# The recurrence of a two-block model: level scores by blocks of 32 tokens, and another order of the products around them

## Chip, cores and metric

One NeuronCore of one Trainium2 chip runs the whole kernel in one launch. The metric is the device time of one execution in microseconds. The kernel before was run three times: median 3115.91 us, lowest 3114.61, highest 3125.12. Engines by the names of the profile: PE (TensorE; PEld is its weight loads), DVE (VectorE), ACT (ScalarE), POOL (GpSimd), SP (SyncE, which issues the weight DMAs here).

## The reference

The model has a first part (an attention block, a second attention block, two MLPs) and a second part with forgetting attention, a gated recurrence of eight heads, and a mixture of 32 experts. Only the recurrence matters here. It sees 16 meta tokens and 512 tokens; each head has 128 keys and 128 values.

```python
log_f_h = jnp.log(f_val)                    # f_val = lb + (1 - lb) * sigmoid(f_h)
k_h = 1.0 - f_val
q_hr = q_h * HGRN_K ** -0.5

def hgrn2_chunk(state, chunk):
    # S_t = diag(f_t) S_{t-1} + k_t v_t^T,  o_t = S_t^T q_t
    q, log_f, k, v = chunk
    b = jnp.cumsum(log_f, axis=1)
    o_inter = jnp.einsum('bchk,bhkv->bchv', q * jnp.exp(b), state)
    diff = b[:, :, None] - b[:, None, :]
    decay = jnp.exp(jnp.where(causal, diff, -jnp.inf))
    scores = jnp.sum(q[:, :, None] * k[:, None] * decay, axis=-1)
    o_intra = jnp.einsum('btsh,bshv->bthv', scores, v)
    b_last = b[:, -1]
    k_dec = k * jnp.exp(b_last[:, None] - b)
    new_state = jnp.exp(b_last)[..., None] * state + jnp.einsum('bshk,bshv->bhkv', k_dec, v)
    return new_state, o_inter + o_intra

o_h = rms_norm(o_h, hgrn_norm_w) * sigmoid(g_h)
```

`q_h`, `f_h`, the values and `g_h` are columns of one product of the normed hidden state with `w_in`. The result does not depend on the length of the chunks.

## The kernel before

**Products.** Activations lie feature-major: 128 features in the partitions, tokens along the free axis. A product with weights is done in three fp32r matmuls per 128x128 weight tile (high x high, high x low part of the activations, low part of the weights x high): helper `product`, lines 508 to 510. A head of the recurrence takes four products: queries (24 matmuls of 512 tokens), gates (48 of 264), values (48 of 264) and output gates (24 of 512). SP loads 1 MB of weights into `raw`; ACT copies them to `whi` (`high`, L1255); DVE forms `wlo` (`low`, L1790), and with that the slot is ready for PE (`w_split`) and `raw` is free for the next DMA. Slot 0 has queries and gates of a head, slot 1 has values and output gates. `psG` holds the products: queries or values in banks 0 and 1, gates or output gates in banks 2 and 3.

**The recurrence in levels.** Chunks are 128 tokens long, four a head. Scores inside a chunk are split by levels: at level l (0 to 6) the tokens go into blocks of 2m with m = 2^l; a query in the upper half of such a block sees the keys of the lower half. DVE writes the differences of the summed log gates to the middle of each block into `R_x[:, l, :]` (14 operations, L2326 and L2327), ACT takes the exponentials of all 7 x 512 columns at once (L1656), and DVE multiplies lower halves by the keys and upper halves by the queries (14 operations, L2339 and L2340; semaphore `r_x`). A level's scores are then one 128x128 matmul of `R_x[:, l, chunk]` with itself (L1070), and the diagonal is one of `R_k` with `R_q` (L1074). Each gives far more than its level's pairs, so DVE multiplies the eight 128x128 results, four to a PSUM bank, by constant masks (L2360) and adds them up (L2363) into `R_at`.

**States.** PE transposes the values (L1044, L1045) and the decayed keys `R_kd` (L1050, L1051) into `psG`; ACT copies them out as `R_vt` and `R_kt`; PE forms the four updates (L1059); DVE chains them to the states `R_S` (L2350, L2352). The output of chunk c is a matmul with the state (L1087) and one with `R_at` (L1089), in bank 3 of `psA`. ACT squares it (L1672), PE sums the squares over the partitions (L1095), ACT takes the root as Ln and Exp (L1676, L1677), DVE refines it (`newton`) and writes `C_oh`.

**Order of a head on PE**, written out by hand in `hgrn_head`: transposes of the values, of `R_kd`, updates; scores of chunk 0; queries of the next head; scores of chunk 1; gates of the next head; outputs of chunk 0; scores of chunk 2; outputs of chunk 1; scores of chunk 3; outputs of chunks 2 and 3; values of the next head; norm sum; output gates of the next head. The scores of a chunk wait for DVE to have read the banks of the chunk before (`r_A`). The order on ACT and DVE is fixed in the same way: each runs its list in program order and waits on semaphores. On DVE a head is: `R_kd`, `R_qb`, levels, `R_g`, states, masks and sums of four chunks, low part of slot 1, `gates` of the next head (from the log gates to the differences), newton and output, low part of slot 0. The eight heads are written as head 0, a hardware loop over heads 1 to 5 or 6, and the rest.

## Time and profile before

| | us |
|---|---|
| median of three runs | 3115.91 |
| the profiled execution | 3106.95 |
| its span | 3105.1 |
| PE busy | 2737.2 |
| DVE busy | 1442.4 |
| ACT busy | 917.4 |
| recurrence, first scan of R_b to that of the last head | 1831.7 to 2189.2 |
| one head | 51.5 |

The profile is of one execution. Busy time is the union of an engine's instructions; matmuls overlap in their pipeline, so a recorded duration (0.275 us for a pass of 128 columns) is longer than the distance from one start to the next (0.11). An f32 matmul shows as two records, a load and a pass each. The granted clock is given as a share of 2.4 GHz: 0.50 is 1.2 GHz.

### The profile page before, as it was taken

What the parts mean: (1) busy time and instruction counts of PE and PEld (TensorE: products, weight loads), DVE (VectorE), ACT (ScalarE), POOL (GpSimd) and SP (SyncE); (2) the same over time, 40 slices, a digit from 0 to 9 for tenths busy, and PEclk for the clock granted to TensorE, in tenths of its full rate; (3) what the DMA queues carried; (4) which work ended last, traced back from release to release, by engine and by line L of the source; (5) the groups of instructions that cost most, each with busy time, mean ns of one, the idle gap of its engine ahead of it and who ended that gap; (6) DMA issues with size and microseconds to landing.
All of it is one profiled execution on the core that took longest, in us unless ns stands there. A gap on an engine that the chain in (4) does not pass through costs nothing. (4 is left out here: it accounts for less than half of the span.)

```text
span 3105.1 us, 40079 instructions
## 1 busy us (share of the span) xinstructions
PE 2737.2 (88%) x15970; PEld 2170.2 (70%) x15970; DVE 1442.4 (46%) x2226; ACT 917.4 (30%) x1395; POOL 60.8 (2%) x168
## 2 busy tenths in 40 slices
PE   7999999999978987999997988888688879999994
PEld 6888789999957874788876767777566654544441
DVE  4222235545686766555555557777722332212112
ACT  3333332222343433222233433333322311111111
POOL 0101100000000000000000000000000000000001
PEclk9999899999988987999998978888798889999997
DMA  2001112222210110322221101111122439999995
GB/s 107 28 34 39 43 53 83 96 93 81 95 54 29 41 41 28 107 86 103 84 79 41 55 14 41 41 41 37 37 71 71 166 126 406 423 423 423 422 422 208
DMA packets 55969, 378.20 MB, mean 122 GB/s; under 512 B 6448, under 2 KB 6464, under 8 KB 13888
## 3 DMA queue, kind: packets, MB, share of 16 engines
q1 hardware_dynamic: 51552, 361.10, 30.1%
q0 software_dynamic: 4320, 15.73, 1.3%
q8 instruction: 70, 1.15, 0.1%
q14 instruction: 27, 0.22, 0.0%
HBM read 365.80 MB, written 11.01 MB: 121 GB/s over the span
## 5 line engine op out<-in xcount | busy, mean ns | idle before, releaser
L508 PE MATMUL psG<-xhi,whi 128*128 128x264 f32 (+1 forms) x1352 | 474.4, 351 | 66.7 <-DVE wlo L1790 37.4
L509 PE MATMUL psG<-xlo,whi 128*128 128x264 f32 (+1 forms) x1352 | 459.2, 340 | 0.0
L510 PE MATMUL psG<-xhi,wlo 128*128 128x264 f32 (+1 forms) x1352 | 456.3, 338 | 0.0
L1790 DVE TENSOR_TENSOR wlo<-raw,whi 128x2048 fp32r<-128x2048 f32 (+2 forms) x144 | 311.3, 2168 | 82.6 <-ACT whi L1255 82.4
L508 PEld LDWEIGHTS psG<-xhi,whi 128*128 128x128 f32 x1352 | 274.3, 203 | 107.1 <-issue 36.5
L1255 ACT ACTIVATE whi<-raw 128x2048 fp32r<-128x2048 f32 (+2 forms) x144 | 259.7, 1809 | 264.4 <-PE psG L510 142.3
L509 PEld LDWEIGHTS psG<-xlo,whi 128*128 128x128 f32 x1352 | 274.3, 203 | 24.7 <-issue 3.1
L510 PEld LDWEIGHTS psG<-xhi,wlo 128*128 128x128 f32 x1352 | 272.5, 202 | 23.1
L2568 DVE SCALAR_TENSOR_TENSOR E_s<-psA,E_l 128x512 f32<-128x512 f32 x17 | 11.8, 691 | 371.3 <-ACT E_l L1541 371.3
L1190 PE MATMUL psA<-E_rawF,E_xg 128*64 128x512 f32 x816 | 178.0, 592 | 0.8 <-DVE E_xg L2547 0.8
L1935 DVE TENSOR_TENSOR h<-h,psG 128x512 f32<-128x512 f32 (+1 forms) x152 | 102.1, 690 | 101.0 <-PE psG L510 100.5
L1190 PEld LDWEIGHTS psA<-E_rawF,E_xg 128*64 128x64 f32 x816 | 58.3, 137 | 117.1 <-issue 116.1
L1175 PEld LDWEIGHTS psG<-E_S,E_v 128*128 128x128 f32 x1088 | 124.5, 194 | 22.2 <-issue 22.2
L795 PE MATMUL psG<-xhi,whi 128*128 128x264 f32 (+1 forms) x400 | 127.3, 318 | 14.0 <-DVE C_hold L1846 10.3
L1175 PE MATMUL psG<-E_S,E_v 128*128 128x128 f32 x1088 | 127.7, 279 | 9.0 <-DVE E_S L2540 9.0
L1212 PE MATMUL psG<-E_rawB,E_hg 128*64 128x512 f32 x544 | 122.9, 605 | 11.7 <-ACT E_hg L1756 11.7
L1363 ACT ACTIVATE M_t<-M_r 128x528 f32<-128x528 f32 (+1 forms) x64 | 40.9, 639 | 294.1 <-DVE M_r L1963 294.1
L508 PE MATMUL psG<-M_hi,whi 128*128 128x264 f32 (+1 forms) x384 | 123.5, 322 | 0.0
L508 PE MATMUL psA<-M_hi,whi 128*128 128x264 f32 (+1 forms) x384 | 123.5, 322 | 0.0
L509 PE MATMUL psA<-xlo,whi 128*128 128x264 f32 (+1 forms) x384 | 123.3, 321 | 0.0
L509 PE MATMUL psG<-M_lo,whi 128*128 128x264 f32 (+1 forms) x384 | 123.2, 321 | 0.0
L510 PE MATMUL psG<-M_hi,wlo 128*128 128x264 f32 (+1 forms) x384 | 123.2, 321 | 0.0
(433 smaller groups left out, 5367.3 us busy)
## 6 DMA issues: line engine op xcount, KB each, us to landing
E_rawF<-in_w_moe SPq DMA_DIRECT2D x102, 1024.0 KB, 21.7
E_rawB<-in_w_moe SPq DMA_DIRECT2D x68, 1024.0 KB, 18.0
raw<-in_w_mlp SPq DMA_DIRECT2D x64, 1024.0 KB, 4.9
E_rawD<-in_w_moe SPq DMA_DIRECT2D x34, 1024.0 KB, 24.5
raw<-in_w_c_h SPq DMA_DIRECT2D x16, 1024.0 KB, 4.8
y_rows<-E_y POOLq DMA_DIRECT2D x17, 512.0 KB, 8.1
raw<-in_w_a_qkv SPq DMA_DIRECT2D x8, 1024.0 KB, 4.9
raw<-in_w_b_kv SPq DMA_DIRECT2D x8, 1024.0 KB, 4.9
```

The source lines that it names most:

```text
L508: pe.matmul(out, whi[:, wslot, wt], xh[:, k, lo:hi], start=(k == 0), stop=False)
L509: pe.matmul(out, whi[:, wslot, wt], xl[:, k, lo:hi], start=False, stop=False)
L510: mm = pe.matmul(out, wlo[:, wslot, wt], xh[:, k, lo:hi], start=False, stop=(k == ks - 1))
L795: pe.matmul(out, whi[:, wslot, wt], xhi[:, k, lo:hi], start=(k == 0), stop=False, skip_group_check=True)
L1175: mm = pe.matmul(psG[:, 2 + c // 4, (c % 4) * P:(c % 4 + 1) * P], E_v[:, t, c * P:(c + 1) * P], E_S[:, t, :], start=(c % 4 == 0 and t == 0 ...
L1190: mm = pe.matmul(psA[at, half, :], E_xg[:, k, at], raw_slot(p, j)[:, kk * D + half * EFF:kk * D + (half + 1) * EFF], start=(k == 0), stop= ...
L1212: mm = pe.matmul(psG[at, half, :], E_hg[:, k, at], raw_slot(p, j)[:, kk * D + half * 512:kk * D + (half + 1) * 512], start=(k == 0), stop= ...
L1255: act.activation(whi[:, s, 0:tiles * P], raw[:, s, 0:tiles * P], ACT.Copy).then_inc(w_high[s], 1)
L1363: act.activation(M_t[:, j, 0:tok], M_r[:, j, 0:tok], ACT.Square).then_inc(m_t, 1)
L1790: dve.tensor_tensor(wlo[:, s, 0:tiles * P], raw[:, s, 0:tiles * P], whi[:, s, 0:tiles * P].bitcast(F32), ALU.subtract).then_inc(w_split[s], 1)
L1935: dve.tensor_tensor(hm, hm, src, ALU.add).then_inc(r_add, 1)
L2568: dve.scalar_tensor_tensor(out=E_s[:, :], in0=psA[:, 0, :], scalar=0.0, in1=E_l[:, :], op0=ALU.min, op1=ALU.subtract).then_inc(e_min, 1)
```

## The change

For the scores of a chunk, `chunk_scores` splits the 128 tokens into four blocks of 32. Levels 0 to 4 and the diagonal are matmuls of a block of 32 tokens with itself: 32 columns of weights, 32 moving columns, the output in the block's own 32 partitions, which is the array's column group b. They are issued level by level, the four blocks in turn. Level 5 is two matmuls of 32x32 (lower 32 tokens of each half against the upper 32), level 6 one of 64x64; neither has a pair that does not belong, so they need no mask. A chunk's results take 256 columns of PSUM, two chunks fill a bank, all four chunks are scored one after the other into banks 0 and 1 without a wait for DVE.

DVE masks the six 32-wide planes of two chunks at a time (128x384), adds them into `R_t` (64 columns), and then moves levels 5 and 6 from PSUM and the four diagonal blocks from `R_t` to their places in `R_at` (seven copies). `R_at` is set to zero once, and `R_mask` is cut from the constant masks by eight copies, both ahead of the first head. Semaphore `r_A` is gone; `r_sc` counts two and `r_at` one a head.

On PE the next head's gates product stands directly behind the scores, then all outputs, then its queries, the norm sum, its values and its output gates; before, the queries stood behind the scores of chunk 0, the gates behind those of chunk 1, the values ahead of the norm sum. On ACT the value copy `R_v` moves behind the decays and the exponentials of `R_x`; the Square comes ahead of the gates' sigmoid, and the copy of the queries behind the gates' logarithm.

```diff
@@ -211,7 +211,8 @@
...
-    R_m = sb("R_m", [P, LEVELS + 1, P], ctx=ph)
+    R_m = sb("R_m", [P, 2, 2, 6, 32], ctx=ph)
+    R_mask = sb("R_mask", [P, 6, 32], ctx=ph)
...
@@ -1021,12 +1022,14 @@
         over()
-        def head_queries(n):
+        def head_gates(n, first=False):
             pe.wait_ge(w_split[0], use("c_h", n, 0) + 1)
+            if not first:
+                pe.wait_ge(r_gm, n)
+            product(1, 0, KC, xhi, xlo, T)
+        def head_queries():
             product(0, 0, 0, xhi[:, :, META:], xlo[:, :, META:], SEQ)
-        def head_gates():
-            product(1, 0, KC, xhi, xlo, T)
         def head_values(n):
             pe.wait_ge(w_split[1], use("c_h", n, 1) + 1)
...
@@ -1036,6 +1039,30 @@
         def head_output_gates(n):
             pe.wait_ge(r_fm, n + 1)
             product(1, 1, KC, xhi[:, :, META:], xlo[:, :, META:], SEQ)
+        def chunk_scores(j):
+            bank, at = j // 2, (j % 2) * 8 * 32
+            def tokens(lo, hi):
+                return slice(j * P + lo, j * P + hi)
+            for l in range(6):
+                for b in range(4):
+                    own, to = tokens(32 * b, 32 * b + 32), slice(32 * b, 32 * b + 32)
+                    out = psA[to, bank, at + 32 * l:at + 32 * l + 32]
+                    start = l == 0 and j % 2 == 0
+                    if l < 5:
+                        pe.matmul(out, R_x[:, l, own], R_x[:, l, own], start=start, stop=False, skip_group_check=True)
+                    else:
+                        pe.matmul(out, R_k[:, META + own.start:META + own.stop], R_q[:, own], start=start, stop=False,
+                                  skip_group_check=True)
+            for b in range(2):
+                pe.matmul(psA[32 * b:32 * b + 32, bank, at + 192:at + 224], R_x[:, 5, tokens(64 * b, 64 * b + 32)],
+                          R_x[:, 5, tokens(64 * b + 32, 64 * b + 64)], start=False, stop=False, skip_group_check=True)
+            return pe.matmul(psA[64:P, bank, at + 192:at + 256], R_x[:, 6, tokens(0, 64)], R_x[:, 6, tokens(64, P)],
+                             start=False, stop=True, skip_group_check=True)
         def hgrn_head(n, first=False, more=True):
@@ -1060,43 +1087,28 @@
                                skip_group_check=True)
             mm.then_inc(r_U, 1)
             pe.wait_ge(r_x, n + 1)
...
+            for bank in range(2):
+                chunk_scores(2 * bank)
+                chunk_scores(2 * bank + 1).then_inc(r_sc, 1)
+            if more:
+                head_gates(n + 1)
+            pe.wait_ge(r_S, n + 1)
+            pe.wait_ge(r_at, n + 1)
+            for c in range(4):
+                t = slice(c * P, (c + 1) * P)
+                pe.matmul(psA[:, 3, t], R_S[:, c, :], R_qb[:, t], start=(c == 0), stop=False, skip_group_check=True)
+                mm = pe.matmul(psA[:, 3, t], R_vt[:, c + 1, :], R_at[:, c, :], start=False, stop=(c == 3),
+                               skip_group_check=True)
             mm.then_inc(r_o, 1)
             if more:
-                head_values(n + 1)
+                head_queries()
             pe.wait_ge(r_sq, n + 1)
             pe.matmul(psA[:, 2, :], ones, R_sq[:, :], start=True, stop=True).then_inc(r_ss, 1)
             if more:
+                head_values(n + 1)
                 head_output_gates(n + 1)
-        head_queries(0)
-        head_gates()
+        head_gates(0, True)
+        head_queries()
         head_values(0)
         head_output_gates(0)
         hgrn_head(0, True)
@@ -1622,12 +1634,8 @@
         def gates_log(n):
-            act.wait_ge(g_done, G0 + GC + 12 + 4 * n + 2)
+            act.wait_ge(g_done, G0 + GC + 12 + 4 * n + 1)
             softplus_log(fold2(R_l[:, :]), psG[:, 2:4, 0:TH]).then_inc(r_fl, 1)
...
@@ -1637,23 +1645,27 @@
             act.wait_ge(r_fv, n + 1)
             act.activation(R_s[:, :], R_s[:, :], ACT.Ln).then_inc(r_lf, 1)
+        def queries(n):
+            act.wait_ge(g_done, G0 + GC + 12 + 4 * n + 2)
+            act.activation(R_q[:, :], psG[:, 0, :], ACT.Copy, scale=P ** -0.5).then_inc(r_q, 1)
         def hgrn_head(n, block1, block0):
             g = GC + 12 + 4 * n
-            act.wait_ge(g_done, G0 + g + 3)
-            act.activation(fold2(R_v[:, :]), psG[:, 0:2, 0:TH], ACT.Copy).then_inc(r_v, 1)
             act.wait_ge(r_b, n + 1)
             for c in range(4):
                 lo, hi = (0, META) if c == 0 else (META + (c - 1) * P, META + c * P)
                 act.activation(R_kd[:, lo:hi], R_b[:, lo:hi], ACT.Exp, scale=-1.0, bias=R_b[:, hi - 1:hi])
                 act.activation(R_d[:, c:c + 1], R_b[:, hi - 1:hi], ACT.Exp)
             act.activation(R_eb[:, :], R_b[:, META:], ACT.Exp).then_inc(r_eb, 1)
+            act.wait_ge(r_d, n + 1)
+            act.activation(R_x[:, :, :], R_x[:, :, :], ACT.Exp).then_inc(r_ex, 1)
+            act.wait_ge(g_done, G0 + g + 3)
+            act.activation(fold2(R_v[:, :]), psG[:, 0:2, 0:TH], ACT.Copy).then_inc(r_v, 1)
             act.wait_ge(r_vT, n + 1)
             act.activation(R_vt[:, 1:NT, :].rearrange("p c n -> p (c n)"), psG[:, 0, :], ACT.Copy)
             act.activation(R_vt[0:META, 0, :], psG[0:META, 1, 0:P], ACT.Copy).then_inc(r_kvs, 1)
-            act.wait_ge(r_d, n + 1)
-            act.activation(R_x[:, :, :], R_x[:, :, :], ACT.Exp).then_inc(r_ex, 1)
             act.wait_ge(r_kT, n + 1)
             act.activation(R_kt[:, 1:4, :].rearrange("p c n -> p (c n)"), psG[:, 1, P:], ACT.Copy)
             act.activation(R_kt[0:META, 0, :], psG[0:META, 3, 0:P], ACT.Copy).then_inc(r_kvs, 1)
@@ -1664,14 +1676,14 @@
             high(*block1, 1, g + 4)
             if block0:
                 gates_log(n + 1)
-                act.wait_ge(r_at, 4 * n + 4)
-                queries(n + 1)
-                gates_sigmoid(n + 1)
             act.wait_ge(r_o, n + 1)
             act.activation(R_sq[:, :], psA[:, 3, :], ACT.Square).then_inc(r_sq, 1)
             if block0:
+                gates_sigmoid(n + 1)
                 gates_to_log(n + 1)
+                act.wait_ge(r_at, n + 1)
+                queries(n + 1)
             act.wait_ge(r_ss, n + 1)
             own.done(act.activation(R_r[:, :], psA[:, 2, :], ACT.Ln, scale=1.0 / P, bias=EPS))
             act.activation(R_r[:, :], R_r[:, :], ACT.Exp, scale=-0.5).then_inc(r_r, 1)
@@ -1682,9 +1694,9 @@
             own.body(n - 1, 5)
             hgrn_head(n, ("c_h", n + 1), ("c_h", n + 2))
         gates_log(0)
-        queries(0)
         gates_sigmoid(0)
         gates_to_log(0)
+        queries(0)
         high("c_h", 1, 0, GC + 12 + 2)
         hgrn_head(0, ("c_h", 1), ("c_h", 2))
         repeat(act, 1, 6, heads)
@@ -2302,6 +2314,12 @@
         over()
+        for b in range(4):
+            rows = slice(32 * b, 32 * b + 32)
+            own.mark(dve.tensor_copy(R_mask[rows, 0:5, :], level_masks[rows, 0:5, rows]))
+            own.mark(dve.tensor_copy(R_mask[rows, 5:6, :], level_masks[rows, 7:8, rows]))
+        own.done(dve.memset(R_at[:, :, :], 0.0))
         def gates(n):
             dve.wait_ge(r_fl, n + 1)
@@ -2354,15 +2372,22 @@
                 if c < 3:
                     own.done(ins)
             ins.then_inc(r_S, 1)
...
+            for bank in range(2):
+                dve.wait_ge(r_sc, 2 * n + bank + 1)
+                within = psA[:, bank, :].rearrange("p (j x) -> p j x", j=2)[:, :, 0:192]
+                own.done(dve.tensor_tensor(R_m[:, bank, :, :, :].rearrange("p j l n -> p j (l n)"), within,
+                                           R_mask[:, :, :].rearrange("p (o l) n -> p o (l n)", o=1).broadcast_to([P, 2, 192]),
+                                           ALU.mult))
+                own.done(dve.tensor_reduce(R_t[:, 64 * bank:64 * bank + 64].rearrange("p (j n) -> p j n", j=2),
+                                           R_m[:, bank, :, :, :].rearrange("p j l n -> p j n l"), AX.X, ALU.add))
+            beside = psA[:, 0:2, :].rearrange("p b (j x) -> p (b j) x", j=2)
+            dve.tensor_copy(R_at[0:64, :, 64:P], beside[64:P, :, 192:256])
+            dve.tensor_copy(R_at[0:32, :, 32:64], beside[0:32, :, 192:224])
+            dve.tensor_copy(R_at[64:96, :, 96:P], beside[32:64, :, 192:224])
+            for b in range(4):
+                rows = slice(32 * b, 32 * b + 32)
+                ins = dve.tensor_copy(R_at[rows, :, rows], R_t[rows, 0:P].rearrange("p (j n) -> p j n", j=4))
+            ins.then_inc(r_at, 1)
             low(*block1, 1)
             if block0:
                 gates(n + 1)
```

## Rows read from the trace of the kernel before

**Rows 1.** The page's first lines: span, and busy time of the engines.
```profile
span 3105.1 us, 40079 instructions
PE 2737.2 (88%) x15970; PEld 2170.2 (70%) x15970; DVE 1442.4 (46%) x2226; ACT 917.4 (30%) x1395; POOL 60.8 (2%) x168
```
**Rows 2.** Windows of one head: stretch, length, busy by engine, clock, DMA share, GB/s.
```profile
1901.97:1905.41 3.44, 3.44 (x16) 3.44 (x17) 2.49 (x6) 2.43 (x2) 0.00 (x0) 0.50 0.03 5
1905.41:1911.60 6.19, 6.19 (x27) 5.03 (x27) 2.69 (x2) 0.00 (x0) 0.00 (x0) 0.91 0.00 0
1911.60:1913.29 1.69, 1.69 (x17) 1.69 (x16) 0.61 (x1) 0.00 (x0) 0.00 (x0) 1.00 0.00 0
1913.29:1919.24 5.95, 5.95 (x52) 5.95 (x51) 2.78 (x3) 0.00 (x0) 0.00 (x0) 1.00 0.00 0
1919.24:1923.90 4.66, 4.66 (x44) 4.66 (x42) 2.89 (x3) 1.90 (x3) 0.00 (x0) 1.00 0.02 4
1923.90:1929.97 6.07, 1.70 (x9) 1.03 (x7) 5.91 (x6) 0.60 (x1) 0.00 (x0) 0.76 0.00 0
1929.97:1937.65 7.68, 7.68 (x49) 7.68 (x49) 5.51 (x12) 1.77 (x3) 0.00 (x0) 0.75 0.42 138
1937.65:1944.07 6.42, 6.42 (x28) 4.84 (x27) 5.91 (x13) 5.33 (x13) 0.00 (x0) 1.00 0.00 0
1944.07:1953.51 9.44, 4.03 (x19) 2.73 (x17) 8.55 (x19) 6.26 (x9) 0.00 (x0) 0.68 0.33 111
...
1953.51:2005.04 51.53, 41.82 (x244) 37.17 (x245) 37.56 (x60) 18.27 (x30) 0.00 (x0) 0.83 0.12 41
```
**Rows 3.** Waits of PE in 1902 to 1953.5: total us, times, longest.
```profile
PE psA L1089 <- DVE R_at L2363: 2.9, 2, 2.6
PE psG L1050 <- DVE R_kd L2332: 2.5, 1, 2.5
...
PE psA L1070 <- DVE R_x L2340: 1.9, 1, 1.9
...
PE psG L508 <- DVE wlo L1790: 1.5, 1, 1.5
...
PE psA L1059 <- ACT R_kt L1659: 1.0, 1, 1.0
```
**Rows 4.** Timeline pieces: start, length, instruction, form, count (runs of passes and loads).
```profile
1919.68 1.73 PE L1070 MATMUL psA<-R_x 128*128 128x128 f32 x14
...
129.43 0.43 PEld L629 LDWEIGHTS psA<-A_w,A_vt 128*64 128x64 f32 x6
...
2512.27 0.97 PEld L1146 LDWEIGHTS psG<-con,N_s 128*128 128x128 f32 x8
...
2638.69 3.60 PE L1190 MATMUL psA<-E_rawF,E_xg 128*64 128x512 f32 x16
...
1937.65 1.02 PE L1095 MATMUL psA<-R_sq,con 128*128 128x512 f32 x2
```
**Rows 5.** Groups of DVE by line, 1902 to 1953.5: busy us, mean ns, idle before.
```profile
L2363 DVE TENSOR_REDUCE R_at<-R_m 128x128 f32<-128x1024 f32 x4 | 7.8, 1948 | 0.1
L2360 DVE TENSOR_TENSOR R_m<-psA,C_con 128x512 f32<-128x512 f32 x8 | 5.4, 690 | 10.4 <-PE psA L1070 8.9 <-PE psA L1074 1.4
...
L2350 DVE COPY R_S<-psA 128x128 f32<-128x128 f32 x1 | 0.3, 277 | 0.0
```
**Rows 6.** Windows again: ACT's logarithm, three stretches of DVE, the last head.
```profile
1919.44:1921.39 1.95, 1.95 (x20) 1.95 (x19) 0.61 (x1) 1.89 (x3) 0.00 (x0) 1.00 0.00 0
1929.75:1939.78 10.03, 9.81 (x56) 9.12 (x57) 7.85 (x19) 2.81 (x5) 0.00 (x0) 0.79 0.32 105
1940.00:1947.78 7.78, 5.25 (x27) 4.11 (x26) 7.50 (x9) 7.20 (x14) 0.00 (x0) 0.98 0.00 0
1897.14:1901.84 4.70, 2.37 (x8) 1.85 (x8) 4.70 (x14) 2.23 (x5) 0.00 (x0) 0.50 0.45 190
2209.61:2234.55 24.94, 14.52 (x82) 11.72 (x82) 21.06 (x24) 4.25 (x5) 0.00 (x0) 0.77 0.12 43
```
**Rows 7.** Timeline of PE in head 0, where the updates start.
```profile
1845.54 2.37 PE L1059 MATMUL psA<-R_vt,R_kt 16*128 16x128 f32 x8 [2.89 <-ACT R_kt L1659]
```

More of the change, by code:

```diff
@@ L329, in build @@
                                    "levels"))
-    r_vT, r_kT, r_kvs, r_U, r_S, r_sc, r_A, r_at, r_o, r_sq, r_ss, r_r, r_end = (
-        sem(f"hgrn_{x}") for x in ("v_turned", "k_turned", "turned_read", "updates", "states", "scores", "masked",
+    r_vT, r_kT, r_kvs, r_U, r_S, r_sc, r_at, r_o, r_sq, r_ss, r_r, r_end = (
+        sem(f"hgrn_{x}") for x in ("v_turned", "k_turned", "turned_read", "updates", "states", "scores",
                                    "matrix", "outputs", "squares", "norm_sums", "root", "head_over"))
@@ L1062, in hgrn_head @@
             pe.wait_ge(r_x, n + 1)
-            for j in range(5):
-                if j < 4:
-                    t = slice(j * P, (j + 1) * P)
-                    for l in range(LEVELS):
-                        if l % 4 == 0 and j:
-                            pe.wait_ge(r_A, 8 * n + 2 * j - 1 + l // 4)
-                        mm = pe.matmul(psA[:, l // 4, (l % 4) * P:(l % 4 + 1) * P], R_x[:, l, t], R_x[:, l, t],
-                                       start=(l % 4 == 0), stop=(l == 3), skip_group_check=True)
-                        if l == 3:
-                            mm.then_inc(r_sc, 1)
-                    pe.matmul(psA[:, 1, 3 * P:4 * P], R_k[:, META + j * P:META + (j + 1) * P], R_q[:, t],
-                              start=False, stop=True, skip_group_check=True).then_inc(r_sc, 1)
-                if j == 0 and more:
-                    pe.wait_ge(r_gm, n + 1)
-                    head_queries(n + 1)
-                if j == 1 and more:
-                    head_gates()
-                if j:
-                    c = j - 1
-                    t = slice(c * P, (c + 1) * P)
-                    if c == 0:
-                        pe.wait_ge(r_S, n + 1)
-                    pe.matmul(psA[:, 3, t], R_S[:, c, :], R_qb[:, t], start=(c == 0), stop=False, skip_group_check=True)
-                    pe.wait_ge(r_at, 4 * n + c + 1)
-                    mm = pe.matmul(psA[:, 3, t], R_vt[:, c + 1, :], R_at[:, c, :], start=False, stop=(c == 3),
-                                   skip_group_check=True)
+            for bank in range(2):
[10 more added lines that the diff above has]
+                               skip_group_check=True)
             mm.then_inc(r_o, 1)
             if more:
-                head_values(n + 1)
+                head_queries()
             pe.wait_ge(r_sq, n + 1)
@@ L1096, in hgrn_head @@
             if more:
+                head_values(n + 1)
                 head_output_gates(n + 1)
-        head_queries(0)
-        head_gates()
+        head_gates(0, True)
+        head_queries()
         head_values(0)
@@ L1624, in gates_log @@
         def gates_log(n):
-            act.wait_ge(g_done, G0 + GC + 12 + 4 * n + 2)
+            act.wait_ge(g_done, G0 + GC + 12 + 4 * n + 1)
             softplus_log(fold2(R_l[:, :]), psG[:, 2:4, 0:TH]).then_inc(r_fl, 1)
-        def queries(n):
-            act.wait_ge(g_done, G0 + GC + 12 + 4 * n + 1)
-            act.activation(R_q[:, :], psG[:, 0, :], ACT.Copy, scale=P ** -0.5).then_inc(r_q, 1)
         def gates_sigmoid(n):
@@ L2356, in hgrn_head @@
             ins.then_inc(r_S, 1)
-            for j in range(4):
-                for bank in range(2):
-                    dve.wait_ge(r_sc, 8 * n + 2 * j + bank + 1)
-                    dve.tensor_tensor(R_m[:, 4 * bank:4 * bank + 4, :], psA[:, bank, :].rearrange("p (l n) -> p l n", l=4),
-                                      level_masks[:, 4 * bank:4 * bank + 4, :], ALU.mult).then_inc(r_A, 1)
-                dve.wait_ge(r_A, 8 * n + 2 * j + 2)
-                dve.tensor_reduce(R_at[:, j, :], R_m[:, :, :].rearrange("p l n -> p n l"), AX.X, ALU.add).then_inc(r_at, 1)
-                if j < 3:
-                    dve.wait_ge(r_at, 4 * n + j + 1)
+            for bank in range(2):
[14 more added lines that the diff above has]
+            ins.then_inc(r_at, 1)
             low(*block1, 1)
@@ L2379, in heads @@
         def heads(n):
-            own.body(n - 1, 10)
+            own.body(n - 1, 14)
             hgrn_head(n, ("c_h", n + 1), ("c_h", n + 2))
```

## Prediction, made before the changed kernel was run

> **What bounds the kernel now.** I read the page first. It covers 3105.1 us [rows 1]; the execution took 3106.95 us, so 1.85 us lie around the span, and the median of the three runs, 3115.91 us, is 9 us above it. Sums below are made against 3106.95 and then carried to the median. The change touches only the eight heads of the recurrence, some 420 us of the span. The granted-clock rows and the waits of one head are what decides there.
>
> One head, from its first score to that of the next, takes 51.54 us, and the next one 51.53; nine stretches add up to it [rows 2]. In order: scores of chunk 0 (3.44 us, clock 0.50, which is 1.2 GHz; TensorE had done little since 1944 in the head before); the next head's queries (6.19); scores of chunk 1 (1.69); its gates (5.95); two chunks of scores with the outputs between them (4.66); the tail of the outputs and a wait (6.07, of which PE is busy 1.70); the values (7.68, clock 0.75); norm sum and output gates (6.42); transposes, state updates and waits (9.44). PE is busy in 41.75 of the 51.54 us, DVE in 37.33. No engine is full: the head is a ring of dependences, and PE, which holds most of it, waits five times [rows 3]: 2.9 us for the reduced matrix R_at, 1.5 for the low half of weights that DVE makes behind R_at, 2.5 for R_kd, 1.0 for R_kt, 1.9 for the levels R_x. That is 9.8 us a head.
>
> **The new scores on PE.** Every f32 matmul is two passes in the trace (64 records of a line for 32 matmuls). Before, a head has 4 x 8 = 32 matmuls, 64 passes; the 14-pass run gives (1.73 - 0.275) / 13 = 0.112 us a pass at full clock [rows 4]. After, a chunk has 24 matmuls of 32x32 output, two more of 32x32 and one of 64x64: 27, so 108 a head and 216 passes. More than three times the passes, so their price is what the forecast hangs on. No row has a 32-column weight tile. Bounds, all from [rows 4]:
> - Six loads of 64 columns with 16-column matmuls between them: (0.43 - 0.137) / 5 = 0.059 us a pass. It is the densest stretch of passes. Eight with 128 weight columns and one moving column: (0.97 - 0.19) / 7 = 0.111. So the short pass goes with the columns of weights, some 0.83 ns each at these two points, with little fixed part; 32 columns make 0.03, as long as nothing else binds.
> - Column groups do overlap: the sixteen 512-column passes that alternate between two 64-column groups start every (3.60 - 0.592) / 15 = 0.20 us, while two such passes in one group (norm sum) are 1.02 - 0.592 = 0.43 apart. The second pass of one matmul runs beside the first of the next group. If this holds for four groups, a matmul costs one pass, not two.
>
> The low end is 108 x 0.032 = 3.5 us a head. With no overlap and 0.059 a pass it is 216 x 0.059 = 12.7. The high end, each pass as dear as one with full weights, is 216 x 0.112 = 24.2. I take 8.1, midway between the first two: the overlap row speaks for the low one, while the scores start at the half clock and the tile width changes eight times a head (32 to 64 columns and back). That is about what the four chunks cost now (3.44 + 1.69 and two of about 1.8 in the 4.66), so PE gains no busy time here. The Trainium skill (TensorEngine Tiling (Array Packing), Key Properties) says that a change of tiling mode drains the engine; at, say, 0.1 us for each, an estimate of mine between a pass of 0.059 and one of 0.20, the eight would add 0.8 us, and the sum can do without it.
>
> **The waits.** On DVE the 8 mask products (0.69 each) and 4 reductions (1.95 each) go, 13.4 us with gaps [rows 5]. In their place: two products of 128x384 (0.55 each, by columns), two reductions of 384 columns into 64 (0.75 each), three copies from PSUM and four from SBUF (0.28 for a 128x128 one; some 2.0 in all), about 4.6. Half of it lies beside the second half of the scores; what is left behind the last score, 3.4 us, lies beside the next head's gates product. If that cover went, R_at would cost these 3.4. So both the 2.9 and the 1.5 go. On ACT the exponentials of R_x (3.17) move ahead of R_v and R_vt, so R_kt no longer stands behind them; R_kd is ready earlier for the reason below. A copy R_vt (0.8 of the 2.5) and one R_kt (1.0) remain exposed. The last stretch becomes 9.44 - 1.75 - 1.9 = 5.8.
>
> The gates product comes straight behind the scores, which start at half clock. I charge it like the values product, which also starts at half clock: 7.7 instead of 5.95 (that is its low end; at half clock throughout it would be 11.9). The values, now behind the queries, are charged at full clock, 5.95.
>
> **The sum for a steady head:** scores 8.1, gates 7.7, outputs 16 x 0.112 = 1.8, queries 5.6 (the 6.42 stretch less the norm sum of 0.86), norm sum 0.9, wait for the copied queries 0.2 (0.6 us of ACT beside the norm sum), values 5.95, output gates 5.6, last stretch 5.8. Together 41.6, against 51.54: 9.9 us less.
>
> **What is late next.** Count from the end of the gates product. ACT's logarithm 0.2 + 1.95; DVE from R_s to the last difference 10.0; newton, output and low weights, R_kd and R_qb 7.8; the 14 level products 4.7 [rows 6]. The levels are ready at 24.7. PE needs 1.8 + 5.6 + 0.9 + 0.2 + 5.95 + 5.6 + 5.8 = 25.9 before its next score. DVE is 1.2 us off the bound: covered, but this close no further gain on PE in this part would count in full. The new waits: head_gates waits for r_gm, which DVE gave early in the head before; ACT's queries wait for r_at, done by then; ACT's Square now stands ahead of the sigmoid, and waits for the outputs 1.8 us behind the gates product, inside the logarithm's 1.95. The weight DMAs are issued no later relative to their use, as each low half is made earlier.
>
> **Ends.** Seven periods run from the first head's scores to the last one's: 7 x 9.9 = 69.3. Head 0: PE waits 2.89 for R_kt [rows 7] and then 1.9 for the levels; with R_x's exponentials out of the way 1.0 remains: 3.8 less. DVE's 8 mask copies and the memset fall where DVE waits for the first gates anyway. Last head: 24.94 us from first score to output [rows 6]; after it is 8.1, DVE 3.4, outputs at half clock 3.4, square 1.0, norm sum 1.8, root 1.3, DVE 4.4 = 23.4: 1.5 less. In all 74.6. The execution profiled would be 3032, the median 3115.9 - 74.6 = **3041 us**.
>
> **Rivals.**
> - B, passes that do not overlap: each of the 216 costs 0.059, as in the densest row. Scores 12.7, so 4.6 x 8 = 37 back: 3078. For it: no row shows more than two groups, or passes fed faster for long. Against: the starts 0.20 apart. The Trainium skill (TensorE: Matmul & The Clock Gate, Wait — 56ns, not 53.3ns?) gives an issue time of about 62 ns per matmul where the hardware decoder is off, and a floor of about 25 ns otherwise; by the first the scores would be an estimated 13.4 us, by the second 5.4, and the trace's 0.059 for a load and a matmul is already under the first.
> - C, the clock: gates, outputs and queries all run at 1.2 GHz behind the new scores: 4.2 + 1.8 + 5.6 = 11.6 a head, 81 in all: 3122, no change. Against: the queries now rise to full clock within their stretch, 0.91 [rows 2].
> - D, slower: a 32-column pass costs what one with full weights costs, 0.112, because a small tile saves nothing and the groups do not overlap. Scores 24.2: 16.1 x 8 = 129 more, 3170. It decides from scores of 17.5 us, 0.081 a pass (8.1 + 74.6 / 8). Against: both 64-column rows.
> - E, more than forecast: full overlap, scores 3.5, and gates at full clock: 4.6 x 8 + 1.75 x 7 = 49 more, 2992.
>
> **How the numbers follow.** Forecast 0.58, B 0.16, C 0.06, D 0.09, E 0.11. The forecast's own spread (scores of 5 to 11 us) is 3016 to 3064. The range goes from just short of E, 2998, to beyond B with a partly cold gates product, 3095; D, C and the better half of E lie outside, some 0.2. A measurement of this kernel tells about 0.5%, 16 us, from no change. Faster: forecast, B and E, 0.85; within: C, 0.06; slower: D, 0.09.
>
> **What would show it.** The period between two heads' scans of R_b: 41.6. The 216 passes in about 8 us, and pairs starting within 0.01 us of each other where the column group changes. The wait of PE for R_at and for the low weights gone; what remains is R_vt and R_kt, 0.8 and 1.0. The gates product from clock 0.5. DVE near 28 us a head. Wrong it would be if the scores take over 12 us, if R_x is still the last releaser of the scores by more than 1 us, or if the low clock goes on through the queries.

## The result, and the profile after

The changed kernel takes 2984.51 us (median of 4 runs, 2976.42 to 2994.80) against 3115.51 for the one before: ratio 0.9575, 95% interval 0.9537 to 0.9612, so 131 us faster. The forecast was 3041 with a range down to 2998. The direction was right, the size too small, and the range missed the time at its low end. The first lines of the profile page of the changed kernel, which answer to [rows 1] (3105.1 us):

```profile
span 2986.9 us, 42430 instructions
PE 2681.5 (90%) x17186; PEld 2116.3 (71%) x17186; DVE 1376.7 (46%) x2227; ACT 917.3 (31%) x1395; POOL 60.7 (2%) x168
```

PE has 1216 more matmul passes and is busy 56 us less. I measure the recurrence in each trace from the last write of the stage ahead of it (C_oa) to the last head's output (C_oh). Before:

```profile
1810.80:2234.60 423.80, 335.49 (x1944) 296.16 (x1944) 298.46 (x474) 145.95 (x240) 0.00 (x0) 0.83 0.11 39
```

Of the changed kernel, one head of the recurrence in the order of the code, then the next scores and gates, the last head, and all of the recurrence (windows: stretch, length, busy time and count of PE, PEld, DVE, ACT, POOL, then granted clock, DMA share, GB/s):

```profile
1889.13:1892.54 3.41, 3.41 (x218) 2.98 (x217) 2.77 (x7) 2.65 (x3) 0.00 (x0) 1.00 0.02 5
1892.54:1898.50 5.96, 5.96 (x50) 5.96 (x49) 5.66 (x11) 0.25 (x1) 0.00 (x0) 1.00 0.01 3
1898.50:1900.20 1.70, 1.70 (x18) 1.70 (x17) 0.40 (x1) 1.44 (x3) 0.00 (x0) 1.00 0.27 34
1900.20:1905.84 5.64, 5.64 (x27) 4.60 (x26) 3.00 (x4) 2.24 (x4) 0.00 (x0) 1.00 0.47 177
1905.84:1906.69 0.85, 0.85 (x3) 0.19 (x2) 0.81 (x4) 0.60 (x1) 0.00 (x0) 1.00 0.00 0
1906.69:1912.65 5.96, 5.96 (x50) 5.96 (x49) 5.89 (x16) 5.72 (x13) 0.00 (x0) 1.00 0.01 3
1912.65:1918.21 5.56, 5.56 (x26) 4.46 (x25) 5.35 (x7) 2.87 (x2) 0.00 (x0) 1.00 0.00 0
1918.21:1923.28 5.07, 3.51 (x18) 2.48 (x17) 5.07 (x16) 3.12 (x7) 0.00 (x0) 0.81 0.63 207
1923.28:1928.36 5.08, 5.08 (x217) 4.41 (x216) 3.05 (x7) 2.43 (x2) 0.00 (x0) 0.52 0.00 0
1928.36:1934.33 5.97, 5.97 (x51) 5.97 (x50) 5.57 (x10) 0.00 (x0) 0.00 (x0) 1.00 0.00 0
2096.70:2116.30 19.60, 9.30 (x235) 6.95 (x234) 12.91 (x23) 4.72 (x6) 0.00 (x0) 0.64 0.17 55
1825.10:2116.30 291.20, 264.92 (x3160) 229.52 (x3160) 232.64 (x474) 146.92 (x240) 0.00 (x0) 0.94 0.17 56
```

What to see: in the order of the code they are scores, next gates, outputs, next queries, norm sum, next values, next output gates, transposes with updates. This head's rows add up to 34.15 us where [rows 2] had 51.54. PE stands still only in the last one. The recurrence is 132.6 us shorter. The spans differ by only 118.2, since the unchanged stages ahead of the recurrence took 14.3 us longer in this execution; over all 14 traces of this study the recurrence begins anywhere from 1810.4 to 1825.6. So the experiments below are read by the length of the recurrence, which repeats within 0.4 us for the changed kernel (291.2, and 291.6 in a second trace) and within 1.5 us for a version measured twice below (283.5 and 285.0), and then by the whole time.

The 132.6 us are 118.8 in seven periods between score starts (51.4 to 34.43 on average), 8.4 in head 0 and 5.3 in the last head. The waits of PE in one head, 1889 to 1923.4, answer to [rows 3] (total us, times, longest):

```profile
PE psG L1077 <- ACT R_vt L1668: 0.8, 1, 0.8
PE psA L1086 <- ACT R_kt L1671: 0.7, 1, 0.7
```

Of five waits, 9.8 us, two are left in this head, 1.5 us: the two that the prediction left over. In four of the seven periods PE also waits for R_x, up to 0.4 us:

```profile
PE psA L1057 <- DVE R_x L2358: 1.5, 4, 0.4
```

Over seven periods PE is idle 1.8 us a head, where it was 9.8. The DVE groups of the score matrix in the same head answer to [rows 5] (busy us, mean ns, idle before):

```profile
L2381 DVE TENSOR_REDUCE R_t<-R_m 128x64 f32<-128x384 f32 x2 | 1.7, 856 | 0.1
L2378 DVE TENSOR_TENSOR R_m<-psA,R_mask 128x384 f32<-128x384 f32 x2 | 1.1, 554 | 0.1
L2389 DVE COPY R_at<-R_t 32x128 f32<-32x128 f32 x4 | 0.9, 219 | 0.1
L2384 DVE COPY R_at<-psA 64x256 f32<-64x256 f32 x1 | 0.4, 427 | 0.0
```

With two more copies of 0.28 that is 4.7 us instead of 13.4. The matrix is ready 4.2 us behind the last score, under the 5.96 us of the gates product. The last view is PE's timeline of the first chunk of scores and the start of the second (start, length, instruction, count):

```profile
1889.13 0.53 PE L1057 MATMUL psA<-R_x 128*32 128x32 f32 x38
...
1889.58 0.21 PE L1062 MATMUL psA<-R_x 128*32 128x32 f32 x2
1889.72 0.33 PE L1064 MATMUL psA<-R_x 128*64 128x64 f32 x2
1889.98 0.53 PE L1057 MATMUL psA<-R_x 128*32 128x32 f32 x38
```

Thirty-eight passes start within 0.53 - 0.20 us, 9 ns apart. Record by record, four passes (one in each column group) start 6 to 7 ns apart, and the next four follow 32 ns after the first four; at half clock that is 53 ns. So four column groups run abreast, each taking a pass every 32 ns. The Trainium skill (TensorE: Matmul & The Clock Gate, Wait — 56ns, not 53.3ns?) has starts never under about 25 ns apart; here that holds within a column group (32 ns) and not across four of them, whose starts are 6 to 7 ns apart. A chunk of 0.85 us is 0.47 of such passes, and 0.38 around the one 64-column matmul: a gap of 0.125 ahead of it, 0.107 between its two passes, 0.152 to the next 32-column pass. The Trainium skill (TensorEngine Tiling (Array Packing), Key Properties) says that tiles load and multiply in parallel and that a change of mode drains the engine; the starts 6 to 7 ns apart and the gaps of 0.125 and 0.152 us agree with both, though a gap does not show what the engine does in it.

### The profile page after: what moved, and what is told of

Same layout as the page of the kernel before. It is cut to its first block and busy times, and to the rows that moved or that the text cites. A ratio compares the mean times of both kernels' runs of the same rounds, so it can differ in the third digit from the quotient of the medians.

```text
span 2986.9 us, 42430 instructions
## 1 busy us (share of the span) xinstructions
PE 2681.5 (90%) x17186; PEld 2116.3 (71%) x17186; DVE 1376.7 (46%) x2227; ACT 917.3 (31%) x1395; POOL 60.7 (2%) x168
## 5 line engine op out<-in xcount | busy, mean ns | idle before, releaser
L509 PE MATMUL psG<-xhi,whi 128*128 128x264 f32 (+1 forms) x1352 | 465.5, 344 | 54.6 <-DVE wlo L1802 27.1
L796 PE MATMUL psG<-xhi,whi 128*128 128x264 f32 (+1 forms) x400 | 127.6, 319 | 14.0 <-DVE C_hold L1858 10.3
```

Of the source, the lines that this page charges most:

```text
L509: pe.matmul(out, whi[:, wslot, wt], xh[:, k, lo:hi], start=(k == 0), stop=False)
L796: pe.matmul(out, whi[:, wslot, wt], xhi[:, k, lo:hi], start=(k == 0), stop=False, skip_group_check=True)
```

## The experiments

My theory 1, formed from the two traces: passes of four groups run abreast, so scores cost 3.4 us at full clock and 5.1 at half; the two halves of the change (short scores, and the order of PE and ACT) each remove waits; with few waits left the clock stays at 2.4 GHz. PE spent 143.8 us of the recurrence at half clock before, and 35.2 us in the changed kernel (the mean clocks 0.83 and 0.94 of the two rows above say the same). The expectations below have 150 and 44 for these, which count the last stretch of half clock beyond the end of the recurrence.

**One half alone: the scores.** The new scores and their DVE work, with PE and ACT near the order of before: the next queries and then the gates behind all the scores, the outputs in one block behind the gates, values ahead of the norm sum, and the exponentials of R_x behind R_vt.

> The new scores and DVE steps, with the old order of products on PE and the old order on ACT (queries, then gates behind the scores; values ahead of the norm sum; R_v and R_vt ahead of the exponentials of R_x). Theory 1, the two halves add: the scores with their DVE work give the larger part. A head is then scores 5.1 (half clock) + queries 6.2 + gates 6.0 + outputs 1.7 + values 6.0 + norm sum 0.9 + output gates 5.6 + the old last stretch of 9.4 = 40.9 us, so 10.5 less than before, some 75 to 80 us in all: 3035 to 3040. Rival, the halves need each other (the wait for R_x and the half clock stay and swallow it): less than 50 us, above 3065.

3042.05 us, ratio 0.9762 (0.9742 to 0.9782); the recurrence, then the waits of PE in one head:

```profile
1818.30:2166.40 348.10, 285.50 (x3160) 245.99 (x3160) 232.99 (x475) 145.74 (x240) 0.00 (x0) 0.85 0.14 47
```
```profile
PE psG L1077 <- DVE R_kd L2350: 3.4, 1, 3.4
PE psA L1057 <- DVE R_x L2358: 2.2, 2, 1.2
PE psG L509 <- ACT R_q L1650: 0.8, 1, 0.8
PE psA L1086 <- ACT R_kt L1671: 0.7, 1, 0.7
```

75.7 of the 132.6 us, within the 75 to 80 expected. The waits for R_at and the low weights are gone, those for R_kd and R_x remain. (The row for R_x has two waits, at this head's scores and at the next one's; each is some 1.1 us.)

**The other half alone: the order.** The old scores, masks and reductions, with the gates behind chunk 0, the queries behind chunk 1, the values behind the norm sum, and R_x's exponentials ahead of R_v.

> The old 128-wide scores with masks, and the new order: gates behind chunk 0, queries behind chunk 1, values behind the norm sum, exponentials of R_x ahead of R_v. Theory 1: only the waits for R_kt and R_x (2.9 us a head) and some half clock behind them go, the waits for R_at and the low weights stay: 4 to 6 us a head, 30 to 45 us in all, 3070 to 3085. Rival, order is the main thing: over 80 us, below 3035.

3080.75 us, ratio 0.9868 (0.9846 to 0.9890); again the recurrence, then waits in one head:

```profile
1825.60:2215.20 389.60, 316.50 (x1944) 275.65 (x1944) 296.54 (x474) 147.24 (x240) 0.00 (x0) 0.89 0.12 42
```
```profile
PE psG L508 <- ACT R_q L1629: 3.2, 1, 3.2
PE psA L1089 <- DVE R_at L2362: 2.9, 2, 2.6
```

34.2 us, within the 30 to 45 expected, but not by the waits I had named: the one for the low weights is gone too, and one of 3.2 us for the copied queries R_q, which I had not foreseen, stands in its place.

The halves sum to 109.9, so 22.7 come only with both. Seven periods, from the first head's scores to the last one's, show where: before, scores alone, order alone, and the changed kernel.

```profile
1849.83:2209.61 359.78, 291.37 (x1702) 258.95 (x1702) 260.69 (x414) 127.56 (x210) 0.00 (x0) 0.83 0.11 40
1857.50:2145.57 288.07, 244.90 (x2765) 211.66 (x2765) 201.31 (x407) 127.36 (x210) 0.00 (x0) 0.87 0.14 50
1856.11:2190.28 334.17, 276.10 (x1704) 241.56 (x1703) 258.86 (x413) 128.60 (x211) 0.00 (x0) 0.89 0.12 43
1855.72:2096.70 240.98, 228.47 (x2767) 198.66 (x2766) 201.01 (x406) 128.40 (x211) 0.00 (x0) 0.96 0.17 59
```

PE's idle time is the length less its busy time: 68.4 before, 43.2 and 58.1 with one half, 12.5 with both. One by one the halves take 25.2 and 10.3 us of idle time, together 55.9, which is 20.4 more; of busy time they take 46.5 and 15.3, together 62.9, hardly more than the sum. So the extra is idle time: each half alone leaves PE waiting on what the other half moves. Time at half clock adds up more nearly: 143.8 before, 102.3 and 85.8 with one half, 35.2 with both.

**Scores block by block.** The same 108 matmuls, issued so that one column group's come one behind the other:

```diff
-            for l in range(6):
-                for b in range(4):
+            for b in range(4):
+                for l in range(6):
```

> The changed kernel, with the score matmuls of a chunk issued block by block (six planes of one column group in a row) and not plane by plane. Theory 1, passes overlap because neighbours in the queue stand in different column groups: 24 matmuls of a chunk then take 48 passes of about 0.031 us, 1.5 us instead of 0.38; a head's scores 3.4 + 4.5 = 7.9 at full clock, 8 x 4.5 = 36 us more, about 3020. Rival, short passes are simply issued at 0.008 us wherever they go: no change, 2985. What a measured middle would say: the queue reorders across groups.

3004.65 us, ratio 0.9628 (0.9612 to 0.9644). The recurrence, and the scores of one head:

```profile
1822.10:2136.30 314.20, 289.16 (x3160) 254.35 (x3160) 233.06 (x475) 146.96 (x240) 0.00 (x0) 0.95 0.15 52
1889.10:1895.60 6.50, 6.50 (x218) 6.03 (x217) 3.32 (x7) 2.94 (x3) 0.00 (x0) 1.00 0.01 3
```

23.0 us more; I had expected 36. In a group the passes start 32 ns apart, and only near a change of group do passes of neighbouring groups overlap: the scores take 6.4 us at full clock instead of 3.4, where I had 7.9. So it is groups abreast, and not short passes alone, that make the new scores as cheap as they are; the issue order of the levels is worth 3.0 us a head.

**Level 6 without the wider tile.** The only 64-column matmul becomes two of 32:

```diff
-            return pe.matmul(psA[64:P, bank, at + 192:at + 256], R_x[:, 6, tokens(0, 64)], R_x[:, 6, tokens(64, P)],
-                             start=False, stop=True, skip_group_check=True)
+            for b in range(2):
+                mm = pe.matmul(psA[64 + 32 * b:96 + 32 * b, bank, at + 192:at + 256], R_x[:, 6, tokens(32 * b, 32 * b + 32)],
+                               R_x[:, 6, tokens(64, P)], start=False, stop=True, skip_group_check=True)
+            return mm
```

> The changed kernel, with the 64x64 matmul of level 6 done as two of 32 columns of weights and 64 moving columns, so the tile width never changes in the scores. In the trace of the changed kernel the first 26 matmuls of a chunk take 0.47 us, and from there to the next chunk's first pass it is another 0.38, of which the passes themselves are 0.11. Theory 1, a change of width costs 0.12 to 0.15 us each way: a head's scores go from 3.4 to 2.5 us and 8 x 0.9 = 7 us are saved, about 2977. Rival, the gap is the 64-column matmul itself: no change, 2985.

2983.92 us, ratio 0.9566 (0.9536 to 0.9597), and, measured again, 2978.97, 0.9547 (0.9524 to 0.9570):

> Level 6 as two 32-column matmuls, again, with more rounds: its first trace had a recurrence of 283.5 us against 291.2, while the whole did not tell it from the changed kernel (the parts ahead of the recurrence differ by up to 14 us from run to run). Theory 1: 7 to 8 us less in the recurrence, and 0.2% of the whole, 2977 where the changed kernel has 2985. Rival, it was chance: recurrences overlap and the ratio is the same.

```profile
1822.80:2106.30 283.50, 253.85 (x3224) 221.74 (x3224) 232.76 (x475) 146.95 (x240) 0.00 (x0) 0.95 0.17 58
```

From the first score to the next product it is 2.25 us at full clock instead of 3.41, though there are eight passes more. The recurrence is 7.7 and 6.6 us shorter in the two traces. So the 64-column matmul with its changes of width cost 1.16 us a head: the gaps of 0.125 and 0.152 four times make 1.11 of it. The whole time doesn't tell it: the changed kernel once more, on the same chip as the second comparison, took 2981.71, ratio 0.9560 (0.9533 to 0.9588), and the intervals overlap. What had been expected of that one, whose recurrence took 291.6 us:

> The changed kernel once more, beside the two versions below on the same chip: 2985, ratio 0.957 to 0.959; recurrence in the trace 288 to 294 us, depending on how many heads meet the half clock (four of eight had it during the scores or the norm sum).

**ACT's order back.** On ACT alone, R_v again ahead of the decay exponentials, and the exponentials of R_x behind R_vt:

```diff
+            act.wait_ge(g_done, G0 + g + 3)
+            act.activation(fold2(R_v[:, :]), psG[:, 0:2, 0:TH], ACT.Copy).then_inc(r_v, 1)
             act.wait_ge(r_b, n + 1)
...
             act.activation(R_vt[0:META, 0, :], psG[0:META, 1, 0:P], ACT.Copy).then_inc(r_kvs, 1)
+            act.wait_ge(r_d, n + 1)
+            act.activation(R_x[:, :, :], R_x[:, :, :], ACT.Exp).then_inc(r_ex, 1)
```

> The changed kernel with ACT's old place of the exponentials of R_x (behind R_v and R_vt), all else as changed. The recurrence is read from the trace, from the last copy of C_oa to the last write of C_oh: 291.2 us in the changed kernel, 423.7 before. Theory 1: R_vt waits for the transposes behind the output gates, so the exponentials start 7.9 us later than now, the levels end 4.5 us later, and the half clock comes back in every head (scores 5.0 instead of 3.3, updates 1.8 instead of 1.1): 6 to 7 us a head, recurrence about 335, whole about 3028. Rival, the levels have slack and PE is the bound: under 2 us a head, recurrence below 305.

3031.76 us, ratio 0.9715 (0.9673 to 0.9756), the recurrence 341.4, 50.2 more; waits of PE in one head:

```profile
PE psA L1086 <- ACT R_kt L1671: 2.9, 1, 2.9
PE psA L1057 <- DVE R_x L2358: 2.2, 1, 2.2
PE psG L1077 <- ACT R_vt L1666: 0.8, 1, 0.8
```

2.2 us more for R_kt and 1.8 to 2.3 for R_x, and half clock in 99.0 us instead of 35.2. The recurrence is 6 us longer than expected. A reorder of ACT, 31% busy, is worth more than a third of the change.

**Outputs directly behind the scores,** the gates product after them:

```diff
-            if more:
-                head_gates(n + 1)
             pe.wait_ge(r_S, n + 1)
...
             mm.then_inc(r_o, 1)
             if more:
+                head_gates(n + 1)
                 head_queries()
```

> The changed kernel with the outputs directly behind the scores and the gates product behind them. DVE's masks, sums and copies, which end 4.2 us behind the last score in the changed kernel's trace (4.7 where the scores ran at half clock), lose their cover. Theory 1: PE waits about 4 us a head for R_at, and the gates come later by that and the outputs, so the chain over the logarithm and the levels (24.7 from the end of the gates) is late too: 5 to 7 us a head, recurrence 325 to 340. Rival, the cover costs nothing because DVE's chain decides anyway: under 2 us a head.

3041.86 us, ratio 0.9747 (0.9705 to 0.9789), the recurrence 348.1, 56.9 more; waits in one head:

```profile
PE psA L1097 <- DVE R_at L2388: 3.6, 1, 3.6
PE psA L1057 <- DVE R_x L2357: 2.2, 1, 2.2
PE psG L1077 <- ACT R_vt L1667: 0.8, 1, 0.8
```

The prediction's price of an uncovered R_at, 3.4 us, comes out as 3.6. The rest is a second wait, for R_x, since the DVE chain now starts later, and outputs at half clock (3.2 to 3.4 us instead of 1.7). I had expected 325 to 340 for the recurrence.

**Queries directly behind the scores,** the gates product behind the outputs, ACT's queries copy and Square ahead of the logarithm.

> The changed kernel with the next head's queries directly behind the scores and its gates behind the outputs; ACT copies the queries first and then takes the logarithm. Tells what it is worth that the gates stand directly behind the scores. Theory 1: the chain from the end of the gates to the levels (24.7 us) starts 7.1 us later (queries 5.4, outputs 1.7) while PE's own work is the same, so the levels are 6 to 7 us late a head, with half clock behind it: recurrence 335 to 345. Rival, the order of these two is of no account once R_x's exponentials are early: below 300.

3050.43 us, ratio 0.9775 (0.9732 to 0.9817), the recurrence 355.7, 64.5 more, beyond what I had expected. The chain gates, R_b, R_kd starts later, and PE waits for R_v 3.3 us (ACT is behind), R_kd 2.1 and R_x 1.0; half clock 120.2 us. (ACT copies R_v behind the exponentials of R_x, which come with the late chain.) The 64.5 are the price of this order on PE and ACT together. It matters which product follows the scores: the gates, with which the longest chain begins.

**DVE made later.** Three fills of R_m, 0.70 us each, ahead of the level products, with work and result otherwise the same:

```diff
+            for _ in range(3):
+                own.done(dve.memset(R_m[:, :, :, :, :].rearrange("p b j l n -> p (b j l n)"), 0.0))
             for l in range(LEVELS):
```

> The changed kernel with three memsets of R_m (768 columns, some 0.75 us each) ahead of the level products on DVE: 2.3 us of delay for the levels in each head, no other change. It asks what the wait itself costs and what the clock adds. Theory 1 (the half clock that I charged for did not come because the waits ahead of the scores shrank, and it comes back when they grow): 2.3 us a head less the 0 to 0.2 of slack, plus 2 to 3 us of scores, updates and gates at half clock in every head: 4 to 5 a head, recurrence 323 to 331, half clock in more than 70 us of it (44 in the changed kernel, 150 before). Rival, the clock depends on the scores' own passes: 2.3 a head, 309, half clock unchanged.

3004.60 us, ratio 0.9628 (0.9572 to 0.9683); the recurrence 317.0, 25.8 more, or 3.2 a head, where 4 to 5 had been expected from a cold gates product. PE waits 3.1 us for R_x. The recurrence:

```profile
1810.60:2127.60 317.00, 273.03 (x3160) 236.25 (x3160) 249.84 (x498) 146.90 (x240) 0.00 (x0) 0.88 0.15 52
```

Half clock rises to 74.7 us, in the wait and in the scores (4.6 to 5.1 us up to the next product, where 3.4 is full clock), and the gates product behind them keeps its full-clock time (5.94 to 5.97) in all seven heads. Over seven periods PE's idle time grows from 1.8 to 4.4 us a head and the scores from 4.1 to 4.8 on average. The fills are 2.1 us with 0.5 of gaps between them, so the delay is paid in full: DVE's chain had next to no slack. A wait ahead of the scores long enough to bring the half clock costs 1.2 to 1.7 us beyond itself.

**Scores twice.** Each bank's pair of chunks is computed two times:

```diff
                 chunk_scores(2 * bank)
+                chunk_scores(2 * bank + 1)
+                chunk_scores(2 * bank)
                 chunk_scores(2 * bank + 1).then_inc(r_sc, 1)
```

> The changed kernel with the scores of each bank computed twice (the second time over the first), so 432 passes a head. Asks whether the scores' time stands on the path in full. Theory 1: the chain over gates, logarithm and levels starts behind the scores, so every us of them counts: 3.4 us a head at full clock, 5 at half, 8 heads: 27 to 40 us more, recurrence 318 to 331. Rival, DVE's work beside them hides part: below 310.

3027.05 us, ratio 0.9713 (0.9682 to 0.9744), the recurrence 331.8, 40.6 more, just over the 27 to 40 expected. The doubled scores in head 1, in a later head partly at half clock, and in one at full clock:

```profile
1896.60:1908.20 11.60, 8.45 (x434) 7.11 (x433) 3.30 (x7) 2.86 (x3) 0.00 (x0) 0.85 0.02 4
1977.13:1985.62 8.49, 8.49 (x434) 7.38 (x433) 2.98 (x7) 2.43 (x2) 0.00 (x0) 0.71 0.00 0
2093.54:2100.35 6.81, 6.81 (x432) 5.94 (x433) 3.34 (x7) 2.47 (x3) 0.00 (x0) 1.00 0.00 0
```

6.81 is twice the 3.41 of the changed kernel. Over the eight heads the scores take some 40 us more, and all of it is paid: they lie fully on the path. But 8.5 of the 40 are something else, found in heads 0, 1 and 7 alone:

```profile
PE psA L1057 <- issue: 8.5, 6, 1.7
```

Six stalls of 1.0 to 1.7 us, two in each of these heads, in which nothing the profile shows is awaited. All three heads execute their code for the first time (heads 0 and 7 are written out, head 1 is the first turn of a loop; the turns after it have none). The versions with the narrow level 6, with 224 passes a head, show the same once in the last head (1.9 us) and once in the gates product of head 1 (0.6 to 1.3 us); the changed kernel, with 216, shows none. That this is the supply of instructions is my reading, not shown.

**Three edits on top.** The narrow level 6; the value transposes inside the output-gates product ahead of its sixth step, the R_kd transposes right behind that product; on DVE, R_qb behind the level products:

```diff
+            for k in range(KC):
+                if k == 5:
+                    turn_v(n)
...
+            mm.then_inc(g_done, 1)
+            turn_k(n)
...
-            own.mark(dve.tensor_tensor(R_qb[:, :], R_q[:, :], R_eb[:, :], ALU.mult))
...
             ins.then_inc(r_x, 1)
+            own.mark(dve.tensor_tensor(R_qb[:, :], R_q[:, :], R_eb[:, :], ALU.mult))
```

> Three edits on the changed kernel: level 6 narrow; the transposes of the values inside the output gates product (behind its fifth feature tile) and those of R_kd right behind it; R_qb behind the level products on DVE. In the changed kernel's trace PE waits 0.83 for R_vt and 0.73 for R_kt in every head, and the levels end 0.1 to 0.3 ahead of PE. Theory 1: PE's stretch from output gates to scores shrinks by 1.3 us, DVE's chain by 0.6, the smaller decides: 0.6 a head, plus a little half clock that no longer occurs: recurrence 274 to 280, whole about 2970. Rival, PE alone decides: 1.3 a head, recurrence 270 to 274. Rival on the other side, the transposes wait for R_v inside the product (ACT copies it behind R_x's exponentials) and hold the output gates up: recurrence above 284.

2966.13 us (2960.23 to 2972.58), ratio 0.9524 (0.9503 to 0.9546); on the same chip the changed kernel had 2981.71, so 15.6 us less. The recurrence, then the waits in one head:

```profile
1810.40:2086.80 276.40, 250.96 (x3224) 220.56 (x3224) 232.08 (x474) 147.03 (x240) 0.00 (x0) 0.96 0.18 59
```
```profile
PE psA L1079 <- DVE R_x L2370: 1.7, 2, 0.8
PE psA L1099 <- ACT R_kt L1684: 0.7, 1, 0.7
```

15.2 us less in the recurrence, about the same as in the whole, and as expected; the intervals of the two ratios still overlap a little, so it is the recurrence that shows the gain. The narrow level 6 by itself gave 6.6 to 7.7 of it; the other two edits were not run one by one. The wait for R_vt is hidden, and the one for R_x is back, 0.8 us at this head's scores and as much at the next one's: PE has passed DVE's chain, which now sets the period.

## Why the prediction was right in direction and too small

The forecast had 74.6 us; the recurrence gave 132.6, so 57.9 were missed, on the scale of rival E. By its own terms:

- **The scores, 8.1 us: the step that failed.** Measured 3.4 at full clock and 5.1 at half, 4.0 on average over eight heads: some 33 us of the miss. The bounds were 3.5 and 12.7, and I took their middle though the only row with two column groups [rows 4] spoke for overlap, with the half clock as one of the reasons. Yet the new scores ran at full clock in five of eight heads, where the first chunk of the old ones ran at half clock in all eight. Which heads still meet the half clock is open: the head shown and the next one have the same two waits, and their scores ran at 1.00 and 0.52. The low end was also reached by the wrong count: I had one 32 ns pass per matmul. In the trace a pass costs 9 ns, since four run abreast, and the 64-column matmul with its two changes of width makes the rest. Block by block (6.4 us) and without the wider tile (2.25) bracket that.
- **The gates, 7.7: failed.** 5.96 in six of the seven heads and some 0.4 more in one, so (7.7 - 5.96) x 7 - 0.4 = 12 us. I compared with the values product of before, which starts behind 6.07 us in which PE was busy for 1.70 [rows 2]. Here the gates start behind 3.4 to 5.2 us of unbroken scores, and even after scores at half clock (0.52) the ones shown ran at 1.00.
- **The last stretch, 5.8: too high.** 4.2 at full clock, 4.7 where PE also waited for R_x (four periods), 5.07 where the updates ran at half clock; 4.6 on average, so 1.2 x 7 = 8 us. The two copies remain as predicted. I took the old time of the updates, 2.37 us at half clock; at full clock they take 1.35.
- **Head 0, 3.8: too low.** 8.4: the old kernel also waited 2.7 us for R_q there, which I had not read and which is 0.8 now, and R_kt fell from 2.9 to 0.7, R_x from 1.9 to 0. With the last head (19.60 against my 23.4, which is the scores again) the ends account for the rest.
- **Near enough:** outputs 1.70 (1.8), queries 5.64 (5.6), norm sum with its wait 0.85 (1.1), values 5.96 (5.95), output gates 5.56 (5.6); DVE's new score work 4.7 (4.6) and its cover by the gates product; the waits for R_at, low weights and R_kd gone; DVE at 28.3 to 29.0 us a head (near 28); DVE's chain next in line: in the head shown the levels end at 1888.92 and the scores start at 1889.13. It came nearer than the 1.2 us that I gave it: from the end of the gates product to the next scores it was 24.3 us on average and not 25.9, and in the four periods with a wait for R_x, where the chain decides, 24.4 (24.7).
- **The rivals.** B and D (no overlap) fall with the 9 ns, C (half clock through the queries) with the rows at 1.00 for gates, outputs and queries. E had the mechanism, full overlap and gates at full clock, though its 3.5 for the scores rests on the wrong count above; at 2992 it is still above the 2984.5 measured, as it left out the last stretch and head 0. I gave it 0.11 and drew the range to stop short of it.

That the halves give more together than one by one was not in my sum. Nor was what waits cost in clock: with them gone, the matmuls behind them run at full clock too. Half clock fell from 143.8 to 35.2 us of the recurrence, and rose to 99.0 again with ACT's old order alone.

## What to carry to other kernels

Small f32 matmuls were cheap here when consecutive ones went to different column groups of one width (9 ns a pass, against 32 within a group): interleave the groups in the issue order, and keep the widths equal. In a ring of dependences put behind the short work the large product with which the longest chain begins, and look at what the lightly loaded engines do ahead of a needed value: ACT's order alone was worth 50 us. Two changes that each leave a wait behind can give more together than one by one (132.6 against 109.9 us), so try them together before dropping either. Where a price lies between two bounds, weigh the row with the same mechanism above the midpoint, and let the range reach the end that this row supports.

## What the runs showed of the hardware

- Four 32-column passes start 6 to 7 ns apart in four column groups, and each group takes its next after 32 ns at 2.4 GHz and 53 ns at 1.2: over 52 passes that is 9 ns a pass, and 14 at 1.2 GHz.
- At a change between 32- and 64-column tiles the next pass starts 0.125 us later one way and 0.152 back, at full clock; without the eight changes of a head 1.16 us went.
- Scores at half clock mostly did not hand their clock on: with R_m filled late they ran at half clock, and the gates product behind them took its full-clock time in all seven heads. With ACT's old order it took 0.2 to 1.6 us more in five of the seven heads, so this does not hold each time.
- 432 small passes a head with as many weight loads, in code executed for the first time, came with stalls of PE of 1.0 to 1.7 us, two a head, and not in later turns of the loop. With 224 passes one of 1.9 us came in the last head, and with 216 none.
